# Row sums by the residual addition and squares on ScalarE for two of a decoder layer's four LayerNorms

**Trace summary.** One profiled execution on the slowest core, in us unless ns is written; L12 is line 12 of the kernel. 1 busy time (PEld: TensorE's weight loads), 2 busy tenths in 40 slices (PEclk: granted clock), 3 DMA queues, 4 the chain that ended last, 5 costly groups with the idle time before them and its releaser, 6 DMA issues.

```text
span 1346.5 us, 20645 instructions; the slowest of 8 cores (1333.8 to 1346.5 us)
## 1 busy us (share of the span) xinstructions
PE 1294.0 (96%) x6540; PEld 612.3 (45%) x6540; DVE 639.4 (47%) x915; ACT 319.7 (24%) x725; POOL 244.3 (18%) x438
## 2 busy tenths in 40 slices
PE   5999999999999999999998979999999999999996
PEld 4444444554444444444443434444444444444442
DVE  2312134521111566387887977767433552221354
ACT  1112211122222004446363433332111001111000
POOL 2533100100000002032333432222221000000000
PEclk9999999999999999999999989999999999999998
DMA  8999987789866955643677898899995225443031
GB/s 163 118 165 172 138 139 163 147 130 146 129 118 132 172 143 112 136 96 97 142 177 208 183 210 202 205 168 149 213 169 98 94 79 141 78 79 63 17 110 63
DMA packets 134359, 183.94 MB, mean 137 GB/s; under 512 B 89968, under 2 KB 94064, under 8 KB 131696
## 3 DMA queue, kind: packets, MB, share of 16 engines
q0 software_dynamic: 25488, 88.16, 40.6%
q1 hardware_dynamic: 108480, 93.42, 27.8%
q10 hardware_dynamic: 288, 1.05, 0.2%
HBM read 199.30 MB, written 39.39 MB: 177 GB/s over the span
## 4 chain that ended last, share of the span: by engine, by line
PE 86%; DVE 4%; DMA 3%; issue 3%; SPq 1%; ACT 1%; POOL 1%; DVEq 0%; POOLq 0%; ACTq 0%
PE ps L423 85%; DMA arena<-arena 2%; SPq L577 1%; DMA arena<-wf_in 1%; DVE arena L506 1%; DMA arena<-x 1%; DVE arena L1098 1%; DVE arena L550 0%; DVE arena L523 0%; PE ps L431 0%; PE ps L1249 0%; DVE arena L1132 0%; ACT arena L1400 0%; DVE arena L1118 0%; DVE arena L554 0%
## 5 line engine op out<-in xcount | busy, mean ns | idle before, releaser
L423 PE MATMUL ps<-arena 128*128 128x512 bf16 (+2 forms) x6080 | 1273.0, 371 | 24.5 <-DMA arena<-arena 11.1
L423 PEld LDWEIGHTS ps<-arena 128*128 128x128 bf16 x6080 | 587.5, 98 | 691.5 <-issue 42.0
L706 DVE SCALAR_TENSOR_TENSOR arena<-arena,ps 128x512 bf16<-128x512 f32 x176 | 121.0, 688 | 378.7 <-PE ps L423 375.6
L682 ACT ACTIVATE arena<-ps 128x512 f32<-128x512 f32 x132 | 78.8, 597 | 288.1 <-PE ps L423 288.1
L506 DVE SCALAR_TENSOR_TENSOR arena<-arena,ps 128x512 f32<-128x512 f32 x128 | 87.4, 683 | 112.7 <-PE ps L423 112.4
L738 POOL DMA_DIRECT2D arena<-wf_in x88 | 48.1, 546 | 444.4 <-PE ps L423 419.5
L550 DVE SCALAR_TENSOR_TENSOR arena<-arena 128x1024 f32<-128x1024 f32 x64 | 82.1, 1283 | 67.6 <-POOL arena L538 67.6
L523 DVE BATCH_NORM_STATS2 arena<-arena 128x6 f32<-128x512 f32 x128 | 88.7, 693 | 19.4 <-DVE arena L506 18.7
L536 POOL TENSOR_SCALAR arena<-arena 128x1 f32<-128x1 f32 x64 | 16.3, 254 | 408.9 <-DVE arena L529 408.8
L554 DVE SCALAR_TENSOR_TENSOR arena<-arena 128x1024 f32<-128x1024 f32 x64 | 81.6, 1275 | 1.2 <-DVE arena L550 1.1
L687 ACT ACTIVATE arena<-ps 128x512 f32<-128x512 f32 x44 | 26.2, 598 | 134.7 <-PE ps L423 134.7
(11 more groups left out here) (108 smaller groups left out, 450.8 us busy)
## 6 DMA issues: line engine op xcount, KB each, us to landing
arena<-wf_in POOLq DMA_DIRECT2D x88, 512.0 KB, 7.5
resid<-arena SPq DMA_DIRECT2D x48, 512.0 KB, 4.5
arena<-resid SPq DMA_DIRECT2D x48, 512.0 KB, 4.6
arena<-wf_out POOLq DMA_DIRECT2D x44, 256.0 KB, 10.6
out<-arena SPq DMA_DIRECT2D x16, 512.0 KB, 2.6
arena<-x SPq DMA_DIRECT2D x14, 512.0 KB, 6.1
arena<-lngb POOLq DMA_DIRECT2D x10, 512.0 KB, 12.8
arena<-wmi POOLq DMA_DIRECT2D x4, 1024.0 KB, 20.1
```

The lines of the kernel that those rows point to most:

```text
L423: ins = e.matmul(out, l, r, start=(i == 0), stop=(i == n - 1))
L682: e.activation(sg[n % 2], ps(key), AF.Silu).then_inc(free(key), 1)
L706: e.scalar_tensor_tensor(H[:, hslot(f, j), tg * TG:(tg + 1) * TG], sg[n % 2], factor, ps(uk), ALU.mult, ALU.mult).then_inc(free(uk), 1)
```

**Timings so far.**

- median of three runs: 1344.89 us (1344.88 to 1348.62)
- profiled execution, its own time: 1348.11 us
- span of its slowest core (core 5): 1346.5 us; the eight cores 1333.8 to 1346.5 us
- TensorE matmuls busy: 1294.0 us (96%), 6540 instructions
- mean 128x128 by 128x512 matmul, whole span: 371 ns
- VectorE, ScalarE, GpSimd busy: 639.4, 319.7, 244.3 us (47%, 24%, 18%)
- TensorE busy, 0 to 470 us: 454.15 of 470 us
- TensorE busy, 610 to 660 us (mixer): 49.14 of 50 us
- TensorE busy, 850 to 1330 us (second SwiGLU): 480.00 of 480 us

**Task.**

```python
def _layernorm(x, g, b):
    mu = jnp.mean(x, axis=-1, keepdims=True)
    var = jnp.mean(jnp.square(x - mu), axis=-1, keepdims=True)
    return (x - mu) * lax.rsqrt(var + LN_EPS) * g + b

# x: (8, 2048, 1024) float32; one layer; ALPHA = 2 ** 0.25
h = _layernorm(ALPHA * h + 0.5 * _swiglu(h, w_ffn1_in, w_ffn1_out), ln1_g, ln1_b)
h = _layernorm(ALPHA * h + _parallel_mixer(h, ...), ln2_g, ln2_b)          # this norm changes
h = _layernorm(ALPHA * h + _memory_attention(h, mem, ...), ln3_g, ln3_b)   # and this one
h = _layernorm(ALPHA * h + 0.5 * _swiglu(h, w_ffn2_in, w_ffn2_out), ln4_g, ln4_b)
```

**Change tried.** For LayerNorm tiles 16 to 47 the two residual additions also leave their row sums in `moments`; GpSimd turns them into the negative mean; ScalarE squares the centred row into `nb` (its value there is overwritten by the later cast) and leaves the row sum of squares; GpSimd divides it by the width and goes on as before, and the centring adds the negative mean. VectorE's two statistics and their joining are gone for these tiles. The constants of the planned times have new values. Tiles 0 to 15 and 48 to 63 keep their statistics.

```diff
@@ -35,9 +35,9 @@
 HT = 228.4
 STEP = 3.46
 YT = 4.75
-PACE = dict(lead=16.844, win=59.927, tile0=59.656, ltile=23.86, a1=9.972, atile1=10.84, atile2=9.464, f2=34.164, step2=4.098)
-FX = (-38.334, -19.782, -19.824, -12.787)
-WI2 = (-84.046, -68.868, -63.043, -53.054)
+PACE = dict(lead=16.844, win=59.717, tile0=62.028, ltile=24.066, a1=11.108, atile1=10.84, atile2=9.947, f2=34.63, step2=4.31)
+FX = (-38.192, -20.606, -23.304, -14.295)
+WI2 = (-84.031, -69.294, -63.682, -53.444)
 M0 = F1 + 2 * HT - PACE["lead"]
 WIN = PACE["win"]
 TILE = WIN / 4
@@ -52,13 +52,13 @@
 STEP2 = PACE["step2"]
 HT2 = 40 * STEP2 + 16 * YT
 
-MIX = dict(sc=-3.688, mask=-1.008, pm=1.775, add=3.666, mul=0.982, sb=7.196, o=4.872, osq=6.569, ostd=6.688, osg=2.552,
-           on=11.24, on_tr=9.096, pool=0.22, pool_xt=3.804, out=20.918)
-ATT = dict(exp=5.517, rec=5.714, norm=9.692, et=9.226, out=19.857)
-
-KV = 3.568
+MIX = dict(sc=-6.271, mask=-2.078, pm=1.758, add=5.123, mul=-11.988, sb=9.294, o=4.364, osq=6.694, ostd=6.688, osg=1.596,
+           on=9.9, on_tr=10.112, pool=-3.57, pool_xt=7.934, out=20.918)
+ATT = dict(exp=3.824, rec=8.719, norm=9.14, et=10.741, out=20.387)
+
+KV = 0.363
 PB = dict(sc=2, pm=3, o=4, pool=5, as1=0, as2=4)
-LN = dict(mom=0.285, var=1.827, std=1.7, cen=3.588, nrm=6.78, nb=8.565, store=8.235, tr=11.686)
+LN = dict(neg=0.802, sq=2.471, mom=2.507, var=-11.536, std=1.363, cen=4.757, nrm=6.767, nb=8.184, store=8.235, tr=9.933)
 
 
 def t_ffn(f, half, s):
@@ -130,11 +130,11 @@
 
 
 
-PROJ_AT = dict(f=(0.922, 8.689, 8.227, 7.889), i=(13.675, 22.59, 23.323, 20.219), q=(33.534, 31.608, 34.035, 34.056),
-               g=(25.598, 43.601, 44.871, 53.435), v=(45.622, 47.826, 42.212, 53.869))
+PROJ_AT = dict(f=(2.653, 6.877, 4.004, 8.094), i=(13.403, 22.59, 23.323, 20.219), q=(33.781, 33.341, 34.035, 34.415),
+               g=(25.377, 43.544, 48.105, 53.435), v=(38.044, 61.603, 42.212, 57.356))
 PROJ = sorted([(kind, j, off) for kind, offs in PROJ_AT.items() for j, off in enumerate(offs)], key=lambda t: t[2])
-MIXW = dict(tanh=2.283, log=12.566, log_h=-2.629, cum=16.346, cum_h=0.151, exp=22.126, exp_h=1.446, nexp=22.057, kd=19.87,
-            kd_h=4.419, gl=17.547, g=25.861, kt=24.626, kt_h=12.333, qd=-0.33)
+MIXW = dict(tanh=2.283, log=12.585, log_h=-2.376, cum=16.32, cum_h=0.151, exp=22.079, exp_h=1.548, nexp=20.501, kd=19.87,
+            kd_h=4.419, gl=17.547, g=25.861, kt=29.564, kt_h=11.059, qd=-0.685)
 T_Q = [off for kind, j, off in PROJ if kind == "q"]
 
 
@@ -503,7 +503,13 @@
                     cs = slice(nh * 512, nh * 512 + 512)
                     e.wait_ge(sem(f"z_load{n % 4}"), 16 * (n // 4 + 1))
                     e.wait_ge(full(key), after(key))
-                    e.scalar_tensor_tensor(zt[n % 4][:, cs], zt[n % 4][:, cs], ALPHA, ps(key), ALU.mult, ALU.add).then_inc(free(key), 1)
+                    if 16 <= n < 48:
+                        mom_read(e, n - 2)
+                        e.scalar_tensor_tensor(zt[n % 4][:, cs], zt[n % 4][:, cs], ALPHA, ps(key), ALU.mult, ALU.add,
+                                               accum_out=moments[n % 2][:, 6 * nh:6 * nh + 1]).then_inc(free(key), 1)
+                    else:
+                        e.scalar_tensor_tensor(zt[n % 4][:, cs], zt[n % 4][:, cs], ALPHA, ps(key), ALU.mult, ALU.add).then_inc(
+                            free(key), 1)
 
         def res_done(e, g):
             for nh in range(2):
@@ -513,27 +519,61 @@
             if n >= 2:
                 xt_done(e, SEQ[n - 2])
 
+        def mom_read(e, n):
+
+            if 16 <= n < 48:
+                e.wait_ge(sem("ln_neg"), n - 15)
+            else:
+                e.wait_ge(sem("ln_var"), n + 1 if n < 16 else n - 31)
+
         def ln_mom_dve(e):
             for n, g in enumerate(SEQ):
+                if 16 <= n < 48:
+                    continue
+                m = n if n < 16 else n - 32
                 for nh in range(2):
                     yield t_res(g, nh) + LN["mom"]
                     e.wait_ge(free(("y", g, nh)), after(("y", g, nh)))
                     if n >= 2:
-                        e.wait_ge(sem("ln_var"), n - 1)
+                        mom_read(e, n - 2)
                     e.bn_stats(moments[n % 2][:, 6 * nh:6 * nh + 6], zt[n % 4][:, nh * 512:nh * 512 + 512]).then_inc(
                         sem("ln_mom"), 1)
                 yield t_res(g, 1) + LN["var"]
-                e.wait_ge(sem("ln_mom"), 2 * n + 2)
+                e.wait_ge(sem("ln_mom"), 2 * m + 2)
                 if n >= 4:
                     e.wait_ge(sem("ln_out"), n - 3)
                 e.bn_aggr(stat[n % 4][:, 0:2], moments[n % 2]).then_inc(sem("ln_var"), 1)
+
+        def ln_neg_pool(e):
+
+            for n in range(16, 48):
+                g = SEQ[n]
+                yield t_res(g, 1) + LN["neg"]
+                res_done(e, g)
+                e.wait_ge(sem("ln_out"), n - 3)
+                m = moments[n % 2]
+                e.tensor_scalar(stat[n % 4][:, 0:1], m[:, 0:1], m[:, 6:7], -1.0 / D, ALU.add, ALU.mult).then_inc(sem("ln_neg"), 1)
+
+        def ln_sq_act(e):
+
+            for n in range(16, 48):
+                g = SEQ[n]
+                yield t_res(g, 1) + LN["sq"]
+                e.wait_ge(sem("ln_neg"), n - 15)
+                nb_free(e, n)
+                e.activation(nb[n % 2], zt[n % 4], AF.Square, bias=stat[n % 4][:, 0:1],
+                             accum_out=stat[n % 4][:, 1:2]).then_inc(sem("ln_sq"), 1)
 
         def ln_stat_pool(e):
             for n, g in enumerate(SEQ):
                 yield t_res(g, 1) + LN["std"]
                 s = stat[n % 4]
-                e.wait_ge(sem("ln_var"), n + 1)
-                e.tensor_scalar(s[:, 2:3], s[:, 1:2], LN_EPS, None, ALU.add).then_inc(sem("ln_st"), 1)
+                if 16 <= n < 48:
+                    e.wait_ge(sem("ln_sq"), n - 15)
+                    e.tensor_scalar(s[:, 2:3], s[:, 1:2], 1.0 / D, LN_EPS, ALU.mult, ALU.add).then_inc(sem("ln_st"), 1)
+                else:
+                    e.wait_ge(sem("ln_var"), n + 1 if n < 16 else n - 31)
+                    e.tensor_scalar(s[:, 2:3], s[:, 1:2], LN_EPS, None, ALU.add).then_inc(sem("ln_st"), 1)
                 e.wait_ge(sem("ln_st"), n + 1)
                 e.tensor_tensor(s[:, 3:4], s[:, 2:3], mhalf[:, 0:1], ALU.pow).then_inc(sem("ln_rstd"), 1)
 
@@ -547,7 +587,8 @@
                 yield r + LN["cen"]
                 e.wait_ge(sem("ln_rstd"), n + 1)
                 e.wait_ge(sem(f"ln_gain{name}"), 16)
-                e.scalar_tensor_tensor(z, z, s[:, 0:1], g_by, ALU.subtract, ALU.mult).then_inc(sem("ln_cen"), 1)
+                centre = ALU.add if 16 <= n < 48 else ALU.subtract
+                e.scalar_tensor_tensor(z, z, s[:, 0:1], g_by, centre, ALU.mult).then_inc(sem("ln_cen"), 1)
                 yield r + LN["nrm"]
                 e.wait_ge(sem("ln_cen"), n + 1)
                 e.wait_ge(sem(f"ln_shift{name}"), 16)
@@ -1455,7 +1496,7 @@
         @block.scalar
         def _(e):
             weave(ln_load_act(e), const_act(e), x_xt_act(e), ffn_silu_act(e, 0), prep_act(e),
-                  mix_proj_act(e), mix_log_act(e), mix_exp_act(e), mix_decay_act(e), mix_osq_act(e), mix_pool_act(e),
+                  ln_sq_act(e), mix_proj_act(e), mix_log_act(e), mix_exp_act(e), mix_decay_act(e), mix_osq_act(e), mix_pool_act(e),
                   att_exp_act(e), att_norm_act(e), ffn_silu_act(e, 1))
 
         @block.vector
@@ -1466,7 +1507,7 @@
 
         @block.gpsimd
         def _(e):
-            weave(ln_gain_pool(e), const_pool(e), x_load_pool(e), ffn_wi_pool(e, 0), ffn_wo_pool(e, 0), ln_stat_pool(e), ln_nb_pool(e), prep_load_pool(e),
+            weave(ln_gain_pool(e), const_pool(e), x_load_pool(e), ffn_wi_pool(e, 0), ffn_wo_pool(e, 0), ln_neg_pool(e), ln_stat_pool(e), ln_nb_pool(e), prep_load_pool(e),
                   mix_load_pool(e), att_load_pool(e), mix_decay_pool(e), mix_sb_pool(e), mix_orstd_pool(e),
                   ffn_wi_pool(e, 1), ffn_wo_pool(e, 1))
 
```

**Effect.** The kernel now needs 1.4% more time.

The changed kernel takes 1366.56 us (median of six runs, 1359.21 to 1376.45) against 1347.47 us for the kernel before in its runs (1344.88 to 1351.59). The ratio is 1.0143, with an interval of 1.0111 to 1.0175. The profiled execution's slowest core is core 0 with a span of 1374.9 us; the fastest core's is 1357.0, so all eight are slower than before. Some executions of either kernel are 6 to 19% slower, with a lower granted clock on some of the cores; all ratios leave them out.

The account below looks back on a forecast made before the run. TensorE was taken to bound the kernel nearly everywhere. Of up to about 28 us at stake in attention, a quarter returns, some 4 us of idle time and 2 to 3 us of clock, giving 1339 us, range 1329 to 1349 us.

Parts of the forecast that it names:

- the new orders move little: In the mixer proper: TensorE is already full there, so the new orders change little; no size was given.
- Transposes start sooner but land no faster.: Attention's stretch: a shorter VectorE queue starts DMA transposes earlier, landing time unchanged; TensorE's end wait for them 11.1 us.
- A quarter of the stake comes back from a lighter VectorE.: Attention, 700 to 810 us: VectorE loses 19.3 us of statistics; some 4 us idle and 2 to 3 us clock return.
- The stake: Attention, 700 to 810 us: 16.9 us of TensorE idle plus some 11 us of lower clock, up to about 28 us.
- The squares wait for `nb` and hold ScalarE back: 16 attention tiles: squares awaiting transposes delay exponentials and scalings half a microsecond each, 1352 us; slower by over 0.3%: 0.18.
- The square: ScalarE, each changed tile: an added pass over 1024 columns, estimated 1.3 us with its read; ScalarE has room.
- The accumulator read on VectorE: Residual additions in attention's stretch: if read as ScalarE's are, 198 ns each, 28 reads give back 5.5 us.
- 441 matmuls: Attention's stretch: each takes 396 ns against 371 over the whole span, at lower clock; some 11 us more.

**Why the prediction was wrong.**

**The main cause.** The changed kernel is 1.43% slower because, in its new orders, the DMA transposes that attention tiles wait for are in flight together with the weight loads of the second SwiGLU, and both land late. On the slowest core one transpose took 18.39 us, and TensorE stood still for 15.0 us of it; over 455 to 1000 us its matmuls wait 28.5 to 36.2 us a core for transposes, where the kernel before waits 6.8 to 13.9. With those weight loads cut to a fraction in both kernels, the changed one and the one before take the same time to within about half a per cent, 0.9940 and 0.9938 of the original. With the old operations in the new orders the kernel is already 1.04% slower (0.52 to 1.56%).

The loss lies in two stretches. In the mean of the cores TensorE idles 26.8 us from 700 to 860 us, where it idled 18.2 before, and 10.2 us from 860 to 1000 us, where it idled 0.2. With small weight loads the changed kernel idles 16.1 and 0.2 us there. The old operations in the new orders idle 25.1 us in the first stretch but only 1.4 in the second, so the second part is not shown to come from the orders alone.

**The new orders were given no price: the step that failed.** The forecast said that in the mixer, where TensorE is full, the new orders move little, and it had no term for them anywhere else. For the mixer this held: from 510 to 700 us TensorE idles 6.6 us a core, after 4.8. But the forecast took the operations to be the change, and the new orders in the attention's stretch, and behind it among the attention tiles of the second SwiGLU, stood at nothing without a reason. With the old operations the new orders cost 1.04% by themselves, of 1.43%. The trace of the kernel before had the warning: DMA engines 0.80 to 0.97 busy, and transposes as TensorE's longest waits. In that stretch a move of a few microseconds decides which transfers meet: two weight loads that went out 8.1 us apart, the first landed after 5.8, go out 5.5 us apart in the changed kernel, while the first takes 8.4, and the two transposes issued beside them took 18.4 and 17.2 us.

**"Transposes start sooner but land no faster."** Right that the transposes set the end, wrong in taking their landing time as a constant. The kernel before had no transpose over 12 us among 273 issued from 700 to 860 us; the changed one has 14 of 261, up to 18.4 us. Late landings by themselves are not new: from 860 to 1000 us 19 of 88 took over 12 us before, up to 18.3, while TensorE idled 0.2 us a core. There the changed kernel has 46 of 106, up to 30.1 us, and TensorE idles 10.2 us a core. The idling also cost clock: on the slowest core TensorE ran no matmul from 788 to 800 us, the granted clock fell to 0.50, its lower level of 1.2 GHz, and was back at 1.00 from 806 us.

**"A quarter of the stake comes back from a lighter VectorE."** The stake was up to 28 us of idle time and lower clock from 700 to 810 us. It did not come back, even where no transpose landed late. With small weight loads in both kernels, VectorE is busy 100.0 us of 700 to 850 us in the changed one and 123.7 in the one before (core 0), TensorE 133.4 and 135.0, and the times lie within the same few microseconds, 1342.2 to 1346.3 and 1342.1 to 1344.6 us. VectorE at 81%, and 89% in one window, looked like a limit, but TensorE's own waits named transposes first, 11.1 of 16.0 us, and only 1.7 us of VectorE. ScalarE's long wait for VectorE's row maximum did fall, from 40.7 to 13.5 us from 700 to 830 us, and the kernel was slower all the same.

**"The squares wait for `nb` and hold ScalarE back", the way named to the other side (1352 us).** The wait exists: 11 to 28 us a core in the changed kernel. Yet with the squares of all tiles from the first attention tile on written elsewhere, no square waited, and the kernel was still 1.60% slower than before (1.04 to 2.16%). So this was not the main way in which time was lost. The wait goes largely with the same late transposes: with the small weight loads it is 2 to 8 us a core. The new operations in the old orders are 2.70% slower, with squares waiting 33 to 44 us a core and TensorE waiting 12.4 to 19.7 us a core for exponentials; there the wait seems to cost, but no run took it away alone. So the operations needed other orders than the old ones, and the new ones let loads and transposes meet.

**The sizes.** The square was estimated at 1.3 us with its read and measured 1147 + 188 ns. The accumulator read on VectorE was feared at 198 ns and took 82 ns. The forecast's stake of 28 us is a little large, since its 441 matmuls are those of 700 to 830 us and its idle time that of 700 to 810 us; and half a microsecond on each of 16 tiles gives 1353 us, not 1352.

**What stays open.** A weight load, two transposes and a store meet in both kernels; the stretch in which they do moves 203 GB/s in the kernel before and 98 GB/s in the changed one. What differs in the traces is that an earlier weight load is still in flight in the changed one; no run set the loads apart in the changed kernel, and in the kernel before transposes also met two loads after 845 us and landed within 8.3 us, so this alone may not be the reason. The runs with small weight loads take away the loads' bytes, and do not tell the sharing of the DMA engines from the traffic of eight cores at the memory. Which of the constants brings the transfers together was not tried either.

**What to carry to other kernels.**

A busy engine is not a limit until the bottleneck engine's own waits name it: here VectorE was 81% busy, and taking 24 us from it, with small weight loads in both kernels, gave TensorE nothing. Where DMA engines are as busy as here (0.80 to 0.97) and DMA transposes lie on the path, treat their landing time as the thing that a change of order changes: list which weight loads will be in flight with them and with each other, and look at the longest landing, not the median, and at whether anything waits for it. To split a change of operations from a change of order, run each alone, and then cut the suspected traffic in both kernels: equal times say that the loss needs that traffic.

**What the runs showed of the hardware.**

- Busy DMA engines can move little: from 790 to 810 us of the changed kernel's slowest core they are 0.98 busy and move 127 GB/s, where in the kernel before they are 0.97 busy and move 213. From 784 to 800 us two transposes and a casting weight load, with the end of an earlier load and stores and loads of the residual, passed 1.57 MB at a mean of 98 GB/s, in slices down to 8 GB/s, and these three took 16.5 to 18.4 us. The kernel before moved 203 GB/s with the same kinds in flight, and one weight load at a time. With small weight loads no transpose issued from 700 to 860 us took over 11.0 us.
- VectorE's row sum by the addition's accumulator is nearly free: 682 ns for the addition, where it took 676 ns before, and 82 ns for the read, where the statistics of a half row took 690 ns.
- ScalarE's square of 128x1024 from float32 takes 1147 ns and its accumulator read 188 ns.
